# Chunk inverses of the bidirectional scan: 64x64 products in two banks, or packed 32x32 products in one bank each

## The edit

The inverse of each 64x64 matrix is taken by its two 32x32 diagonal blocks. Four strips of 32 partitions hold head and half, so that 64 blocks of 32x32 lie in one tile of 128x512 and one bank takes a whole product. X and its transpose are both made by products (no transposes), for levels 1 to 4. The last level is one corner product of 32x32 blocks for each matrix, and the full transposed inverse is put together in PSUM by products with a unit matrix. The masks on VectorE become one instruction a level, the copies on ScalarE one a product, and the order strings are new.

```diff
@@ -368,9 +369,12 @@
     R.BR = [x_area[:, 2048 * j:2048 * (j + 1)].rearrange("p (a u t) -> p a u t", a=2, t=CH) for j in range(2)]
     a = Shelf("scan_a", SLOT0, 3 * UNIT)
     R.LK = a.take(2048).rearrange("p (a u t) -> p a u t", a=2, t=CH)
-    R.X = a.take3(2 * NCH, CH)
+    wide = a.take(2 * NCH * CH)
+    R.X, R.XP = three(wide, CH), three(wide[:, 0:512], HALF)
+    R.corner, R.swapped = (three(wide[:, 512 + 256 * j:768 + 256 * j], HALF) for j in range(2))
     lows = [area(f"scan_low{j}", SLOT0 + 3 * UNIT + (SPLIT0["w_ro"] + j) % 3 * UNIT, UNIT) for j in range(3)]
-    R.Y, R.XT = three(lows[0], CH), [three(q, CH) for q in lows[1:]]
+    R.YP, R.XTP = (three(lows[0][:, 512 * j:512 * (j + 1)], HALF) for j in range(2))
+    R.XT = [three(q, CH) for q in lows[1:]]
     a = Shelf("scan_head", W3 + 2 * NB * S, 2 * NB * S)
     R.eye, R.centre = a.take(CH), a.take(CH)
     R.rm = a.take(S)
@@ -398,7 +402,10 @@
     a = Shelf("scan_c", W3 + 4 * NB * S, END - W3 - 4 * NB * S)
     R.wg = [a.take3(2, P) for _ in range(2)]
 
-    R.lm = a.take(2 * 6 * CH).rearrange("p (d l a) -> p d l a", d=2, l=6)
+    R.levels = a.take(2 * 6 * CH)
+    R.first = R.levels[:, 0:128].rearrange("p (d t) -> p d t", d=2)
+    R.lm = R.levels[:, 128:384].rearrange("p (d l t) -> p d l t", d=2, l=4)
+    R.unit = R.levels[:, 384:480]
     R.mM = a.take(4 * CH).rearrange("p (d a t) -> p d a t", d=2, a=2)
     assert 48 <= a.top - 16 * CH and a.top <= 48 + 3 * S
     R.TV = [a.take3(NCH, CH) for _ in range(2)]
...
@@ -2904,15 +2915,6 @@
 
 def block(ps, n):
     return ps[:, n * CH:(n + 1) * CH]
-
-
-def pe_to_pairs(g, pe, key, left, right):
-
-    banks = [bank(g, pe, key + (h,)) for h in range(2)]
-    for u in range(2 * NCH):
-        for h in range(2):
-            m = pe_quarter(pe, block(banks[h], u // 2), left[:, u, :], right[:, u, :], h, u % 2)
-    m.then_inc(*pe.up("pe_inverse", ("filled", key + (0,)), ("filled", key + (1,))))
 
 
 def pe_to_heads(g, pe, key, left, right, cross=0):
@@ -2925,27 +2927,78 @@
     m.then_inc(*pe.up("pe_inverse", ("filled", key + (0,)), ("filled", key + (1,))))
 
 
-def pe_last_turned(g, pe, key, left, right):
-
-    banks = [bank(g, pe, key + (d,)) for d in range(2)]
-    for u in range(2 * NCH):
-        m = pe_heads(pe, block(banks[u // NCH], u % NCH), left[:, u, :], right[:, u, :], cross=1)
+def strip(q):
+
+    return slice(HALF * q, HALF * q + HALF)
+
+
+def diagonal(ap, n, q):
+
+    return ap[strip(q), n, strip(q % 2)]
+
+
+def pe_small(pe, out, left, right):
+
+    return pe.e.matmul(out, left, right, start=True, stop=True, skip_group_check=True)
+
+
+def pe_diagonal(g, pe, key, left, right):
+
+    ps = bank(g, pe, key)
+    for n in range(2 * NCH):
+        for q in range(4):
+            m = pe_small(pe, ps[strip(q), strip(n)], left(n, q), right(n, q))
+    m.then_inc(*pe.up("pe_inverse", ("filled", key)))
+
+
+def pe_swapped(g, pe, key, left, right):
+
+    ps = bank(g, pe, key)
+    for n in range(NCH):
+        for p in range(2):
+            for d in range(2):
+                frm, to = 2 * p + 1 - d, 2 * p + d
+                m = pe_small(pe, ps[strip(to), strip(n)], left[strip(frm), 8 * d + n, :], right[strip(frm), 8 * d + n, :])
+    m.then_inc(*pe.up("pe_inverse", ("filled", key)))
+
+
+def pe_corner(g, pe, key, left, right):
+
+    ps = bank(g, pe, key)
+    for n in range(NCH):
+        for p in range(2):
+            for d in range(2):
+                q = 2 * p + d
+                m = pe_small(pe, ps[strip(q), strip(n)], left[strip(q), 8 * d + n, strip(1 - d)], right[strip(q), 8 * d + n, :])
+    m.then_inc(*pe.up("pe_inverse", ("filled", key)))
+
+
+def pe_joined(g, pe, key):
+
+    R = g.R
+    unit = R.unit[:, HALF:2 * HALF]
+    banks = [bank(g, pe, key + (p,)) for p in range(2)]
+    for u in range(0, 2 * NCH, 2):
+        d, n = u // NCH, slot(u // NCH, u % NCH, 0)
+        aside = R.unit[:, 0:2 * HALF] if d == 0 else R.unit[:, HALF:3 * HALF]
+        for h in range(2):
+            for p in range(2):
+                out, q, e = block(banks[p], u // 2), 2 * p + d, 2 * p + 1 - d
+                own, other = strip(2 * (1 - h) + d), strip(2 * (1 - h) + 1 - d)
+                pe_small(pe, out[own, strip(d)], R.XP[strip(q), n + h, :], unit[strip(q)])
+                pe_small(pe, out[other], R.XP[strip(e), n + h, :], aside[strip(e)])
+        for h in range(2):
+            for p in range(2):
+                out, q = block(banks[p], u // 2), 2 * p + d
+                m = pe_small(pe, out[strip(2 * (1 - h) + d), strip(1 - d)], R.corner[strip(q), (n + h) % NCH, :], R.swapped[strip(q), (n + h) % NCH, :])
     m.then_inc(*pe.up("pe_inverse", ("filled", key + (0,)), ("filled", key + (1,))))
 
 
-def pe_turned_pairs(g, pe, key, src):
-
-    banks = [bank(g, pe, key + (j,)) for j in range(2)]
-    for n in range(NCH):
-        m = pe.e.transpose(banks[n // 4][:, n % 4 * P:(n % 4 + 1) * P], src[:, 2 * n:2 * n + 2, :].rearrange("p a t -> p (a t)"), g.ident)
-    m.then_inc(*pe.up("pe_inverse", ("filled", key + (0,)), ("filled", key + (1,))))
-
-
-
-ORDER = {"pe": "mmmaamtaharramarmtammahammahamrtmamamarmaamamaamatammahammaa",
-         "act": "thttttrrrrrthrthmmhhtmmhhmtamhmmmmmmhrhhmmhmmmmmmmh",
-         "dve": "mmmammammmahmatmamamaahammattrrattmamhrahahahamamaahahahmamahhhamhta",
-         "pool": "mmmmrtthhthh"}
+
+ORDER = {"pe": "mmaatamamrharartamhamamaharammmataamaamaaamamamaa",
+         "act": "ttthtrtrrtrrrhthmhthmhhhmmmmmhmhhhmmmmm",
+         "dve": "ammammammammthamamamahaamatrahrhmtaahattaahamahahahahahha",
+         "pool": "mtmmmrhht"}
 
 
 def stages(lane, head, rows, middle, advance, tail):
@@ -3192,25 +3245,20 @@
     for d in range(2):
         pe.wait_ge(g.at("xt", b, 0, d))
 
-    L = R.LM
-    for name, left, right in (("y", L, R.X), ("x", XT, R.Y)):
-        for d in range(2):
-            if name == "y":
+    def first_of(ap):
+        return lambda n, q: diagonal(ap, n, q)
+
+    def packed_of(ap):
+        return lambda n, q: ap[strip(q), n, :]
+
+    for level in range(1, 5):
+        if level == 1:
+            for d in range(2):
                 pe.wait_ge(g.at("unit_added", b, d))
                 pe.wait_ge(g.at("x", b, 0, d))
-            else:
-                pe.wait_ge(g.at("y", b, 1, d))
-            ps = bank(g, pe, (name, b, 1, d))
-            for u in range(8 * d, 8 * d + 8):
-                m = pe_heads(pe, ps[:, u % 8 * CH:(u % 8 + 1) * CH], left[:, u, :], right[:, u, :])
-            m.then_inc(*pe.up("pe_inverse", ("filled", (name, b, 1, d))))
-            yield
-    for level in range(2, 6):
-        for j in (1, 0):
-            pe.wait_ge(g.at("x", b, level - 1, j))
-        pe_to_heads(g, pe, ("y", b, level), L, lambda n: R.X[:, n, :])
-        yield
-        pe_turned_pairs(g, pe, ("xt", b, level - 1), R.X)
+        else:
+            pe.wait_ge(g.at("x", b, level - 1))
+        pe_diagonal(g, pe, ("y", b, level), first_of(R.LM), packed_of(R.XP) if level > 1 else first_of(R.X))
         yield
         if level == 3:
 
@@ -3219,22 +3267,26 @@
                 pe.wait_ge(g.at("masked_products", b, j))
             pe_to_heads(g, pe, ("g1", b), R.LK[:, 1], lambda n: R.TV[o][:, n % 8, :], cross=1)
             yield
-        for j in (1, 0):
-            pe.wait_ge(g.at("y", b, level, j))
-            pe.wait_ge(g.at("xt", b, level - 1, j))
-        if level < 5:
-            pe_to_pairs(g, pe, ("x", b, level), XT, R.Y)
+        pe.wait_ge(g.at("y", b, level))
+        if level > 1:
+            pe.wait_ge(g.at("xt", b, level - 1))
+        pe_diagonal(g, pe, ("x", b, level), packed_of(R.XTP) if level > 1 else first_of(XT), packed_of(R.YP))
+        if level < 4:
+            pe_diagonal(g, pe, ("xt", b, level), packed_of(R.YP), packed_of(R.XTP) if level > 1 else first_of(XT))
         else:
-            pe_last_turned(g, pe, ("xt", b, level), R.Y, XT)
+            pe_swapped(g, pe, ("swapped", b), R.YP, R.XTP)
         yield
+    pe.wait_ge(g.at("x", b, 4))
+    pe_corner(g, pe, ("corner", b), R.LM, R.XP)
+    yield
+    pe.wait_ge(g.at("swapped", b))
+    pe.wait_ge(g.at("corner", b))
+    pe_joined(g, pe, ("xt", b, 5))
+    yield
 
 
 def act_middle(g, act, b):
     R, o = g.R, b % 2
-
-    def whole(name, dst, d, level):
-        key = (name, b, level, d)
-        drain_copy(g, act, key, dst[:, 8 * d:8 * d + 8, :], packed(filled(g, act, key)[:, :]), key)
 
     def both(key, place):
         for j in range(2):
@@ -3244,15 +3296,20 @@
 
     if b >= 2:
         act.wait_ge(g.at("advanced", b - 2))
-    for d in range(2):
-        whole("x", R.X, d, 1)
+    for level in range(1, 5):
+        key = ("x", b, level)
+        drain_copy(g, act, key, R.XP, narrow(filled(g, act, key)[:, :]), key)
         yield
-    for level in range(1, 6):
-        if 1 < level < 5:
-            yield from both(("x", b, level), lambda j: by_two(R.X, j))
-        yield from both(("xt", b, level), lambda j: R.XT[o][:, 8 * j:8 * j + 8, :])
+        if level < 4:
```

(40 more changed lines are left out.)

## The program it belongs to

```python
def rwkv7_scan(r, w, k, v, kk, a):
    def step(state, inp):
        r_t, w_t, k_t, v_t, kk_t, a_t = inp
        sa = jnp.einsum('bhvk,bhk->bhv', state, -kk_t)
        state = (state * w_t[:, :, None, :] + sa[..., None] * (kk_t * a_t)[:, :, None, :]
                 + v_t[..., None] * k_t[:, :, None, :])
        return state, jnp.einsum('bhvk,bhk->bhv', state, r_t)
    ...
```

## Baseline

| | before |
|---|---|
| time, median of 3 runs | 2752.92 us |
| profiled execution, its span | 2756.4 us |
| PE busy | 2667.7 us (97%), 21832 records |
| PEld busy | 2128.7 us (77%) |
| DVE busy | 1462.7 us (53%) |
| ACT busy | 1216.7 us (44%) |
| POOL busy | 302.9 us (11%) |

### One profiled run, no edit

The page is one execution under the profiler, slowest core; times in us unless marked ns, Lnnn a source line. Parts: engine busy times, 40 slices in busy tenths (PEclk is TensorE's granted clock), DMA queues, the critical chain, the costliest instruction groups (busy, mean ns, idle before and its releaser), DMA issues. The chain is left out here.

```text
span 2756.4 us, 50710 instructions
## 1 busy us (share of the span) xinstructions
PE 2667.7 (97%) x21832; PEld 2128.7 (77%) x21832; DVE 1462.7 (53%) x2371; ACT 1216.7 (44%) x2081; POOL 302.9 (11%) x261
## 2 busy tenths in 40 slices
PE   8999999999999999999999999999888988999999
PEld 7887567788888888886488888887676766788887
DVE  3536874744353323444754243497678775652343
ACT  4334763632243222333844233475566765542332
POOL 0023650000000000001200001100222321000000
PEclk9999999999999999999999999999999999999999
DMA  5222002233223232332122223322000001332231
GB/s 188 98 77 93 1 24 92 77 129 112 95 92 110 97 104 95 115 105 86 58 100 103 96 92 107 107 77 93 10 6 11 8 7 66 109 114 92 92 107 62
DMA packets 38717, 227.92 MB, mean 83 GB/s; under 512 B 4400, under 2 KB 8496, under 8 KB 14944
## 3 DMA queue, kind: packets, MB, share of 16 engines
q1 hardware_dynamic: 32720, 201.86, 21.2%
q0 software_dynamic: 5776, 22.82, 2.4%
HBM read 220.41 MB, written 4.26 MB: 82 GB/s over the span
## 5 line engine op out<-in xcount | busy, mean ns | idle before, releaser
L504 DVE TENSOR_TENSOR weights_lo<-ring,weights_hi 128x1024 fp32r<-128x1024 f32 x347 | 428.1, 1234 | 661.2 <-ACT weights_hi L497 656.2
L497 ACT ACTIVATE weights_hi<-ring 128x1024 fp32r<-128x1024 f32 x346 | 364.0, 1053 | 494.2 <-PE bank L729 280.7
L553 PE MATMUL bank<-h_hi,weights_hi 128*128 128x512 f32 x384 | 150.1, 391 | 0.0
L727 PE MATMUL bank<-weights_hi,mlp_p_hi 128*128 128x512 f32 x384 | 149.6, 389 | 0.0
L554 PE MATMUL bank<-h_lo,weights_hi 128*128 128x512 f32 x384 | 149.5, 389 | 0.0
L728 PE MATMUL bank<-weights_lo,mlp_p_hi 128*128 128x512 f32 x384 | 149.4, 389 | 0.0
L729 PE MATMUL bank<-weights_hi,mlp_p_lo 128*128 128x512 f32 x384 | 149.4, 389 | 0.0
L555 PE MATMUL bank<-h_hi,weights_lo 128*128 128x512 f32 x384 | 149.4, 389 | 0.0
L553 PE MATMUL bank<-mlp_h_hi,weights_hi 128*128 128x512 f32 x336 | 130.7, 389 | 0.0
L554 PE MATMUL bank<-mlp_h_lo,weights_hi 128*128 128x512 f32 x336 | 130.7, 389 | 0.0
L555 PE MATMUL bank<-mlp_h_hi,weights_lo 128*128 128x512 f32 x336 | 130.7, 389 | 0.0
(11 more groups left out here) (849 smaller groups left out, 6799.4 us busy)
## 6 DMA issues: line engine op xcount, KB each, us to landing
ring<-in_w_m SPq DMA_DIRECT2D x64, 1024.0 KB, 4.8
ring<-in_w_mb SPq DMA_DIRECT2D x24, 1024.0 KB, 4.8
ring<-in_w_fi SPq DMA_DIRECT2D x22, 1024.0 KB, 4.8
ring<-in_w_fo SPq DMA_DIRECT2D x10, 1024.0 KB, 4.8
ring<-in_w_a SPq DMA_DIRECT2D x7, 1024.0 KB, 4.9
attn_bias<-scratch POOLq DMA_DIRECT2D x16, 448.0 KB, 4.5
ring<-in_w_rg SPq DMA_DIRECT2D x5, 1024.0 KB, 4.9
ring<-in_w_v SPq DMA_DIRECT2D x4, 1024.0 KB, 10.8
```

What stands on the lines that cost most here:

```text
L497: act.e.activation(halves(g, s)[0], raw, ACT.Copy).then_inc(*act.up("act_unit_high", ("high", s)))
L504: lane.e.tensor_tensor(lo, raw, hi.bitcast(F32), ALU.subtract).then_inc(*lane.up(f"{lane.name}_unit_low", ("low", s)))
L553: pe.e.matmul(ps[:, :], hi, xh, start=k == 0, stop=False, skip_group_check=True)
L727: pe.e.matmul(ps[:, :], xh, hi, start=k == 0, stop=False, skip_group_check=True)
```

## Expected

TensorE was taken to bound the scan: 19.4 us a block of inverse work replaced by 16.4 saves 3.0 us a block, 24 us over eight blocks, so 2752.9 falls to 2729 us, range 2702 to 2793 us.

## On the chip

Run time went up by 9.5%.

The kernel after takes 3014.04 us (median of 4 runs, 3011.78 to 3017.14) against 2753.3 us of the kernel before on the same chip (median of 4 runs too): a ratio of 1.0945, with a 95% interval of 1.0932 to 1.0959. It is 261 us slower, where 24 us less were forecast. The profiled execution took 3013.6 us, its span is 3011.9 us.

What follows compares the result with a forecast made beforehand.

Steps and rivals of the forecast that it cites:

- TensorE bounds the scan, by its busy share of 44.95 of 50 us: Steady scan: TensorE bounds the time, busy 44.95 of 50 us, with VectorE at 38.99 and ScalarE at 35.30.
- The records go from 672 to 1728 a block: Inverse on TensorE: 864 products of 32 rows a block, 1728 records in place of 672.
- Half the columns on four strips at once should cost half, 9.5 ns, so 16.4 us a block.: Inverse's new products: 19 ns a 64-column record halves to 9.5 ns; 16.4 us replaces 19.4, saving 3.0 us a block.
- The strongest way to the other side: Inverse's 1728 records at 14 ns each: 24.2 us, 4.8 us a block more, 2791 us; slower by over 0.2%: chance 0.36.
- ScalarE and VectorE lose copies and masks, off the path: A block: ScalarE loses about nine of twenty copies, VectorE six of ten masks; neither bounds the stage, nothing counted.
- TensorE's waits won't grow when each product hangs on one bank: Scan: TensorE's waits, 5 of 50 us, kept from growing when each level hangs on one bank instead of two.

## Afterwards

### Why the prediction was wrong

The main cause of the 261 us: TensorE got its instructions too slowly for the number that the change needs. The change turns 672 matmul records of TensorE a block into 1728, 8448 more in all. Instructions arrive in packets of 256, enough for 128 records with their weight loads, and after each 128 records TensorE stood for up to 2.7 us. With the 32-row products in bfloat16, one record each in place of two and all else as in the change, the kernel took 2806.45 us; with each of those issued twice it took 3018.07 us, as long as the change itself (3014.04 us). These 6912 records cost 211.6 us, 30.6 ns each. The other 50 us, by which the one-record kernel is slower than the kernel before, fit the same price (1536 more records, 33 ns each), but the new order of steps and a lower clock are in them too, and no run separates these. That it is the delivery of the instructions that makes a record cost this is read from the traces (a break each 128 records, also inside a product, and a packet two to three us before each of three restarts looked at); no run changed the delivery itself.

- *TensorE bounds the scan, by its busy share of 44.95 of 50 us.* Right that TensorE's queue sets the pace, but the share said nothing of how many instructions a second it could take. From 2000 to 2250 us the kernel before made 7016 records, and 56 packets came, one each 4.5 us; in the kernel after 59 packets came in the same stretch, one each 4.2 us, and it made 14881 records from 2000 to 2500 us. The stage before was at over nine tenths of the rate that the kernel after reached. Yet it wasn't bounded by that alone: with 2048 records less and the array's work kept near, the kernel before gained 17 us only.
- *The records go from 672 to 1728 a block.* Right: 8448 more in the trace.
- ***"Half the columns on four strips at once should cost half, 9.5 ns, so 16.4 us a block."*** This is the step that failed. Inside a run without a break a record did cost less than that: 127 records in 1.27 us, or (1.27 - 0.19) / 126 = 8.6 ns, by the median duration of 191 ns in that stretch. The price of a record over the stage was 31 ns, and neither more columns nor less work in each record moved it: with most products 96 columns wide in place of 32 the kernel took 2991.58 us, and in bfloat16 with the same number of records 3018.07.
- *The strongest way to the other side: 14 ns a record that doesn't shrink with the columns, 2791 us.* The kind was right, the size wrong by half. 14 ns came from one product of 64 records, which fits within one packet of 128; a burst shorter than a packet can't show what the packets allow. A nearer number stood in the trace of before: 50 us / 1446 records is 34.6 ns each. 1728 - 672 records at that price are 36.5 us a block, 292 us in all, and a time near 3045 us. That it comes near is in part luck, as taking records out of the kernel before gave back 8 ns each.
- *ScalarE and VectorE lose copies and masks, off the path.* Right in kind, and with no effect on the time: VectorE's time in all fell by 19 us and ScalarE's by 26 us, while both stood longer. The count of copies was off: ScalarE has 56 instructions less, seven a block and not nine.
- *TensorE's waits won't grow when each product hangs on one bank.* The waits on other engines stayed small (5.0 us in 11 waits from 2000 to 2500 us for the largest line); the waits that grew have no other engine at their end.

A second effect wasn't in the prediction at all. With TensorE standing about 30% of the time its granted clock in the scan was 0.57 to 0.82, where it had been 0.93 to 1.00. That is, it ran part of the stage at 1.2 in place of 2.4 GHz, and the 64-row products of other stages took longer too (64x128 ones 336 ns in place of 273). With most packed products 96 columns wide the clock was about 0.9, and the time fell by 22 us in all, the added columns included. So the low clock isn't the main cause, but its own price wasn't separated. Nor is it a matter of standing alone: in the kernel before with one-column products added the clock was 0.55 while TensorE was busy 48.5 of 50 us.

The Trainium skill, "Runtime: NRT & Kernel Launch", section "Instruction fetch mechanics", says that each engine's instructions stream in blocks of 16 KiB, 256 instructions each. The trace agrees: 16.4 KB a packet, and a break after 128 records with their weight loads. The section also takes the fetch to be hidden behind a slower dispatch. The measurement decides against that here: the waits before the packed products that end at nothing shown add up to 114.6 us between 2000 and 2500 us.

### What to carry to other kernels

Count the instructions of TensorE over a whole stage beside its busy time. Where a stage already runs at some 30 to 35 ns a record, as this one did, splitting products into more and smaller ones can make it slower by the number of records, however short each is. Here a record cost much the same in float32 or bfloat16, with 32 columns or 96, and one record a product in place of two gave back 208 us. The way back is not sure to pay as much: 2048 records less in the kernel before gave 17 us, as its work and its waits lay close behind. A burst of one product tells nothing of the rate that a stage can hold. Where such a stage turns slow, look for waits that end at nothing shown, at equal numbers of records, and at the intervals of the instruction queue's packets.

### What the runs showed of the hardware

- TensorE made 14881 records in 500 us of the kernel after (34 ns a record with its weight load; 1240 to 1650 in each 50 us), though it made them at 8.6 ns inside a run of 127.
- A packet of 16.4 KB of instructions took 1.0 us on the DMA engine, but they came 4.2 us apart on average (59 in 250 us). Three restarts of TensorE followed a packet by two to three us. What holds the next one back wasn't tried.
- Products of one column with 64 rows and a weight load for each record aren't nearly free. In groups of records most of which have one column, a record took 26 ns at a granted clock of 1.00 and 43 ns at 0.50 where three products in a row lay in one quadrant of the array, and 17 ns at 0.95 and 28 ns at 0.50 where they were spread over the quadrants.
- A granted clock of 0.55 stood beside a TensorE that was busy 48.5 of 50 us, in the kernel with one-column products three in a row.
- 32x32 products on four strips do run beside one another. A record took 8.6 ns at a granted clock of 1.00. An estimate for products one behind the other comes from the transposes of the kernel before, which take the whole array: 8 records of 128 columns in 1.06 us, 0.28 us each, are (1.06 - 0.28) / 7 = 111 ns a record, or 28 ns for 32 columns.
